# Four gate feature tiles computed during the scan's triangle solution, and output products evicted in thirds

**Trace summary.** One profiled execution on the slowest core, in us unless ns is written; L12 is line 12 of the kernel. 1 busy time (PEld: TensorE's weight loads), 2 busy tenths in 40 slices (PEclk: granted clock), 3 DMA queues, 4 the chain that ended last, 5 costly groups with the idle time before them and its releaser, 6 DMA issues. The chain is left out here.

```text
span 1801.0 us, 21382 instructions
## 1 busy us (share of the span) xinstructions
PE 1543.1 (86%) x8268; PEld 986.5 (55%) x8268; DVE 594.6 (33%) x1207; ACT 385.1 (21%) x851; POOL 222.7 (12%) x353
## 2 busy tenths in 40 slices
PE   6999999578887865899997660879699999999998
PEld 3555669345554533566665550768466666665442
DVE  4110001355554422004366589830441011011233
ACT  4000100455554411101213430423010000000010
POOL 0000000243332332000000220322100000000000
PEclk9999999589999976999998785878699999999999
DMA  9202410240000043111001020002114000000111
GB/s 400 102 0 70 135 57 2 65 161 1 1 2 1 1 142 114 51 47 43 27 24 4 17 106 0 25 24 51 41 54 163 36 35 35 35 35 0 47 70 53
DMA packets 58075, 102.66 MB, mean 57 GB/s; under 512 B 18540, under 2 KB 44533, under 8 KB 53566
## 3 DMA queue, kind: packets, MB, share of 16 engines
q1 hardware_dynamic: 54958, 91.79, 15.1%
q0 software_dynamic: 1824, 5.25, 0.9%
q10 hardware_dynamic: 1200, 4.33, 0.6%
HBM read 88.76 MB, written 16.75 MB: 59 GB/s over the span
## 5 line engine op out<-in xcount | busy, mean ns | idle before, releaser
L47 PE MATMUL ogP<-hT,ow 128*128 128x352 f32 x768 | 232.7, 463 | 10.8 <-DMA oo<-in_w_o 10.8
L47 PE MATMUL gfP<-hT,gw 128*128 128x352 f32 x768 | 229.4, 462 | 5.7 <-DMA gw<-in_w_feat 5.7
L47 PEld LDWEIGHTS ogP<-hT,ow 128*128 128x128 f32 x768 | 147.4, 192 | 94.7 <-DMA oo<-in_w_o 12.3
L47 PEld LDWEIGHTS gfP<-hT,gw 128*128 128x128 f32 x768 | 146.6, 191 | 87.3 <-DMA gw<-in_w_feat 5.9
L47 PE MATMUL frontP<-hT,w 128*128 128x352 f32 x384 | 113.9, 459 | 0.0
L201 PE MATMUL tokP<-xc,hT 128*128 128x404 f32 (+1 forms) x288 | 100.8, 512 | 3.2 <-ACT hT L236 3.2
L47 PEld LDWEIGHTS frontP<-hT,w 128*128 128x128 f32 x384 | 72.9, 190 | 41.1 <-issue 0.7
L795 PE MATMUL sP<-zbT,qT 64*128 64x512 f32 (+3 forms) x384 | 80.6, 527 | 14.3 <-DVE nm L902 10.3
L1913 ACT ACTIVATE sg<-ogP 128x1056 f32<-128x1056 f32 x16 | 16.8, 1051 | 328.3 <-PE ogP L47 328.3
L201 PEld LDWEIGHTS tokP<-xc,hT 128*128 128x128 f32 (+1 forms) x288 | 53.0, 185 | 50.5 <-issue 14.1
L821 PE MATMUL poP<-ppT,kvt 128*64 128x256 f32 x528 | 75.5, 408 | 0.0
(11 more groups left out here) (385 smaller groups left out, 2175.6 us busy)
## 6 DMA issues: line engine op xcount, KB each, us to landing
xc<-in_w_ada SPq DMA_DIRECT2D x4, 2048.0 KB, 19.6
xc<-in_cmp_pool SPq DMA_DIRECT2D x64, 128.0 KB, 2.0
gw<-in_w_feat SPq DMA_DIRECT2D x7, 1024.0 KB, 5.0
ow<-in_w_gm SPq DMA_DIRECT2D x7, 1024.0 KB, 4.9
hT<-in_xT SPq DMA_DIRECT2D x4, 1056.0 KB, 8.1
w<-in_w_feat SPq DMA_DIRECT2D x4, 1024.0 KB, 11.1
at_scratch<-region SPq DMA_DIRECT2D x8, 512.0 KB, 2.8
atr<-at_scratch SPq DMA_DIRECT2D x8, 512.0 KB, 3.3
```

What stands on the lines that cost most here:

```text
L47: mm = pe.matmul(out[:, b, 0:TB], w[:, k, ft * P:(ft + 1) * P], x[:, k, b * TB:(b + 1) * TB], start=(k == 0), stop=(k == KT - 1))
```

**Old kernel.**

| | us |
|---|---|
| median of three runs | 1796.01 |
| lowest, highest | 1792.42, 1796.77 |
| the profiled execution | 1802.72 |
| its span, first to last instruction | 1801.0 |
| PE busy in the span | 1543.1 (86%) |
| DVE, ACT, POOL busy | 594.6, 385.1, 222.7 |
| gate products of the output stage, PE busy | 232.7 |

**Computes.**

```
(q_a, kv_a, ..., z_b, gm) = split(h @ w_in)          # gm: 2 x 1024 features
...
o = lax.scan(step, s0, (qc, kc, u, w, gc, a_intra))  # gated delta, the scan
...
gm_a, gm_b = split(sigmoid(gm), 2)
m = gm_a * (o_a @ w_o_nsa) + gm_b * (o_b @ w_o_gdn)
y = x + gate * (m @ w_out)                           # then a final norm
```

**Patch.** Four of the eight gate tiles of the attention half, those of `f` = 4 to 7 (`NPRE = 4`), are computed in the scan, between `turn_ke(0)` and `level_y32(0)`. Each is done in three chunks of 8 matrix products, 12 chunks in all, over three PSUM banks (5 to 7). The weights (512 KB a tile, the first 128 of each 256 columns) are loaded into the two `atr` buffers, two tiles at the start of the scan and two as the buffers come free. ACT takes the sigmoid of each chunk into free columns of `region`, and SP stores the chunks in a new scratch in HBM, `gate_scratch`. The first two loads of `atr` from `at_scratch` wait for the fill to be over.

In the output stage, the units 8, 10, 12 and 14 have no gate product and no sigmoid; SP loads their gates from the scratch into `sg[0]`, once DVE is done with the unit that used it last, and the weights of that `f` are issued behind that load. In all units the output product is now written third by third (`b` outside, `k` inside), with a semaphore step per third, and DVE multiplies a third at a time.

```diff
+def product_chunk(pe, out, w, x, b):
+    for k in range(KT):
+        mm = pe.matmul(out[:, 0:TB], w[:, k, :], x[:, k, b * TB:(b + 1) * TB], start=(k == 0), stop=(k == KT - 1))
+    return mm
...
+        early = [[cut(5376 + b * TB, TB) for b in range(3)], [cut(6432, TB), cut(6432 + TB, TB), cut(8704, TB)]]
+        FILL = [(g, b) for g in range(NPRE) for b in range(3)]
...   SP, scan
                 for i in range(2):
                     sp.wait_ge(st_a[i], 16 * HB)
+                for g in range(NPRE):
+                    if g + 2 < NPRE:
+                        sp.wait_ge(fill_prod, 3 * (g + 1))
+                        gate_weights(g + 2)
+                    sp.wait_ge(fill_out, 3 * (g + 1))
+                    for b in range(3):
+                        sp.dma_start(gates[g, :, b * TB:(b + 1) * TB], early[g % 2][b]).then_inc(st_a[g % 2], 16)
                 for t in range(QT):
                     if t >= 2:
                         sp.wait_ge(chain_mm, 4 * (t - 2) + 4)
+                    if t < 2:
+                        sp.wait_ge(fill_prod, 3 * (NPRE - 1 + t))
...   PE, scan
                 turn_ke(0)
+                pe.wait_ge(t_out, 4 * QT)
+                pe.wait_ge(dec_part, 3 * QT)
+                for u, (g, b) in enumerate(FILL):
+                    if b == 0:
+                        pe.wait_ge(ld_a[g % 2], 16 * (g // 2 + 1))
+                    if u >= 3:
+                        pe.wait_ge(fill_out, u - 2)
+                    product_chunk(pe, ps[:, 5 + u % 3, :], wf[g % 2], hT, b).then_inc(fill_prod, 1)
+                pe.wait_ge(fill_out, len(FILL))
                 level_y32(0)
...   ACT, scan
                 ke_out(0)
+                for u, (g, b) in enumerate(FILL):
+                    act.wait_ge(fill_prod, u + 1)
+                    if b == 0 and g >= 2:
+                        act.wait_ge(st_a[g % 2], 16 * HB + 48 * (g // 2))
+                    act.activation(early[g % 2][b], ps[:, 5 + u % 3, 0:TB], ACT.Sigmoid).then_inc(fill_out, 1)
+                act.wait_ge(st_a[0], 16 * HB + 48 * NPRE // 2)
                 y32_out(0)
...   before the first copy of the recurrence
+                    if t == 0:
+                        act.wait_ge(st_a[1], 16 * HB + 48 * NPRE // 2)
...   output stage
+        early = lambda u: u % 2 == 0 and u // 2 >= KT - NPRE
+        made = lambda u: sum(not early(v) for v in range(u))
...   SP
-                        sp.wait_ge(o_prod, 2 * (f - 1))
+                        sp.wait_ge(o_prod, 6 * (f - 1))
+                    if early(2 * f):
+                        sp.wait_ge(o_out, 3 * (2 * f - 1))
+                        sp.dma_start(sg[0][:], T["gate_scratch"][f - (KT - NPRE)]).then_inc(ld_early, 16)
...   PE
-                    if u:
-                        pe.wait_ge(g_out, u)
-                    product_features(pe, gP, wg[f % 2], hT, c).then_inc(g_prod, 1)
+                    if not early(u):
+                        if u:
+                            pe.wait_ge(g_out, made(u))
+                        product_features(pe, gP, wg[f % 2], hT, c).then_inc(g_prod, 1)
...
-                    if u:
-                        pe.wait_ge(o_out, u)
-                    for k in range(NJ):
-                        for b in range(3):
+                    for b in range(3):
+                        if u:
+                            pe.wait_ge(o_out, 3 * (u - 1) + b + 1)
+                        for k in range(NJ):
...   DVE
-                    dst...  = oP[:, :, 0:TB] * sg[u % 2]
+                    for b in range(3):
+                        part = slice(b * TB, (b + 1) * TB)
+                        dve.wait_ge(o_prod, 3 * u + b + 1)
+                        dve.tensor_tensor(dst[:, part], oP[:, b, 0:TB], sg[u % 2][:, part], ALU.mult).then_inc(o_out, 1)
```

More of the change, by code:

```diff
@@ L40 @@
 CW = 1083
+NPRE = 4
 def product_features(pe, out, w, x, ft):
@@ L1222, in stage_gdn_scan @@
         keT = [pairs(cut(8192 + n * 512, 512)) for n in range(2)]
+        wf = [a[:].rearrange("p h t -> p (h t)").rearrange("p (k n) -> p k n", k=KT) for a in atr]
+        early = [[cut(5376 + b * TB, TB) for b in range(3)], [cut(6432, TB), cut(6432 + TB, TB), cut(8704, TB)]]
+        FILL = [(g, b) for g in range(NPRE) for b in range(3)]
         kbs = [region[0:NS, n * 512:(n + 1) * 512] for n in range(3)]
@@ L1236, in stage_gdn_scan @@
         atD = nc.dram_tensor("at_scratch", (QT, P, H * P), F32, kind="Internal").ap()
+        hT, gates = T["hT"], T["gate_scratch"]
+        fill_prod, fill_out = sem("fill_prod"), sem("fill_out")
         ld, st_out, clear = sem("sld"), sem("sst_out"), sem("sclear")
@@ L1256, in _, with gate_weights @@
                     sp.dma_start(dst[:], T["in"][name]).then_inc(ld, 16)
+                def gate_weights(g):
+                    src = T["in"]["w_gm"][KT - NPRE + g].rearrange("p (k n) -> p k n", k=KT)[:, :, 0:P]
+                    sp.dma_start(wf[g % 2], src).then_inc(ld_a[g % 2], 16)
+                for g in range(2):
+                    gate_weights(g)
                 for t in range(QT):
@@ L1277, in _ @@
                 sp.wait_ge(st_out, 16 * (2 + 2 * NJ))
+                for i in range(2):
+                    sp.wait_ge(st_a[i], 16 * HB + 48 * NPRE // 2)
             @block.gpsimd
@@ L1466, in outputs @@
                 def outputs(t):
-                    pe.wait_ge(ld_a[t % 2], 16 * (t // 2 + 1))
+                    pe.wait_ge(ld_a[t % 2], 16 * (NPRE // 2 + t // 2 + 1))
                     for h in range(H):
@@ L1831, in stage_output @@
         U = 2 * KT
+        early = lambda u: u % 2 == 0 and u // 2 >= KT - NPRE
+        made = lambda u: sum(not early(v) for v in range(u))
+        ld_early = sem("old_early")
         with nc.Block() as block:
@@ L1891, in _ @@
                         mm.then_inc(gate_prod, 1)
-                    if u:
-                        pe.wait_ge(o_out, u)
                     src = (zaT, zbT)[c]
-                    for k in range(NJ):
-                        for b in range(3):
+                    for b in range(3):
+                        if u:
+                            pe.wait_ge(o_out, 3 * (u - 1) + b + 1)
+                        for k in range(NJ):
                             mm = pe.matmul(oP[:, b, 0:TB], wo[f % 2][:, c, k, :], src[:, k, b * TB:(b + 1) * TB], start=(k == 0), stop=(k == NJ - 1))
-                    mm.then_inc(o_prod, 1)
+                        mm.then_inc(o_prod, 1)
             @block.scalar
@@ L1909, in _ @@
                 for u in range(U):
-                    act.wait_ge(g_prod, u + 1)
+                    if early(u):
+                        continue
+                    act.wait_ge(g_prod, made(u + 1))
                     if u >= 2:
-                        act.wait_ge(o_out, u - 1)
+                        act.wait_ge(o_out, 3 * (u - 1))
                     act.activation(sg[u % 2][:].rearrange("p (b t) -> p b t", b=3), gP[:, :, 0:TB], ACT.Sigmoid).then_inc(g_out, 1)
@@ L1947, in _ @@
                             finish(t)
-                    dve.wait_ge(g_out, u + 1)
-                    dve.wait_ge(o_prod, u + 1)
+                    if early(u):
+                        dve.wait_ge(ld_early, 16 * (f - (KT - NPRE) + 1))
+                    else:
+                        dve.wait_ge(g_out, made(u + 1))
                     if u in (5, 7):
@@ L1954, in _ @@
                     dst = mT[:, f, :] if c == 0 else pr[:]
-                    dve.tensor_tensor(dst.rearrange("p (b t) -> p b t", b=3), oP[:, :, 0:TB], sg[u % 2][:].rearrange("p (b t) -> p b t", b=3), ALU.mult).then_inc(o_out, 1)
+                    for b in range(3):
+                        part = slice(b * TB, (b + 1) * TB)
+                        dve.wait_ge(o_prod, 3 * u + b + 1)
+                        dve.tensor_tensor(dst[:, part], oP[:, b, 0:TB], sg[u % 2][:, part], ALU.mult).then_inc(o_out, 1)
                     if c:
-                        dve.wait_ge(o_out, u + 1)
+                        dve.wait_ge(o_out, 3 * (u + 1))
                         dve.tensor_tensor(mT[:, f, :], mT[:, f, :], pr[:], ALU.add).then_inc(step, 1)
@@ L2027, in build @@
     T = {"in": ins, "out": outs}
+    T["gate_scratch"] = nc.dram_tensor("gate_scratch", (NPRE, P, TOK), F32, kind="Internal").ap()
     with ExitStack() as ctx:
```

**Predicted.** PE was taken as the bound, with a scan hole where it idles; -56.8 + 0.7 - 0.5 - 0.8 = -57.4 us, against the median of 1796.0 giving 1738.6 us, range 1730 to 1748.

**After the run.** Run time went down by 3.2%.

The changed kernel took 1739.51 us (median of four runs, 1736.29 to 1742.74) against 1794.64 us before (1792.42 to 1796.77); ratio 0.968, interval 0.9653 to 0.9708. The forecast was 1738.6. In microseconds the ratio is 57.4 us saved (52 to 62), the medians themselves differ by 55.1, and the sum of the prediction was 57.4. Timed again beside the experiments it took 1741.9 us against 1800.24 (0.9671, 0.9652 to 0.969). The profiled execution took 1742.74 us with a span of 1741.0, where before it was 1802.72 and 1801.0: 60.0 us less.

The account below looks back on a forecast made before the run.

Parts of the forecast that it names:

- The bound, and the hole: PE bounds the output stage without gaps, yet idles 56.76 us in the scan; work moved there is worth its full price.
- The dependence through DVE: Scan: PE's levels after the hole, through DVE, pass a late start on in full, an early one up to 9.07 us.
- Part 1: Output stage: four gate products of 14.20 us leave, with loads hidden behind the unit between; -56.8 us.
- Part 2: Scan's hole: the 12-chunk fill takes 56.8 us, so the first level starts slightly later; +0.7 us, ends 0 and +3.
- Part 3: Scan after the hole: PE comes out at full clock, which soon falls; -0.5 us, ends -5.6 and 0.
- Part 4: Output stage: eviction in thirds shortens only unit 15's tail; -0.8 us, ends -0.84 and +3.
- Rival 1: Kinder clock in levels (5.1 us more), final product (3.1) or mid scan (3.7); any two give about 1730 us; chance 0.13.
- Rival 2: Less kind clock: one more fall in the chain, +3.7, and up to +3 from borders or waits; 1742 to 1748; chance 0.11.
- Rivals 3 and 5: Fill at half clock, 1753 to 1795.4 us; or also held up at each chunk by eviction, 1802 us, the latter's chance 0.01.
- rival 3: Scan: fill runs at half clock, partly or wholly, 1753 to 1795 us; chance shared with Rival 4, 0.05 in part, 0.02 fully.
- Rival 4: Output stage: early units' loads land late and PE waits, 1779 us at 10 us over; chance shared with rival 3, 0.05, 0.02.

Follow-up runs that it names:

- e3: The changed kernel with three gate tiles computed in the scan instead of four; 1752.76 us, ratio 0.9754 to the kernel before.
- e4: The changed kernel with five gate tiles in the scan instead of four, all in the first hole; 1737.38 us, ratio 0.9672 to the kernel before.
- e1: The changed kernel with output products evicted whole instead of in thirds, fill in the scan kept; 1746.0 us, ratio 0.9727 to the kernel before.
- e2: The kernel before with output products in thirds alone, no fill, all 16 gate products in the output stage; 1797.72 us, ratio 1.0.
- e5: The changed kernel with two more dense chunks, results unused, in the second hole where PE waits for DVE; 1735.1 us, ratio 0.9648 to the kernel before.
- e8: The changed kernel with each fill chunk waiting until ACT has emptied the chunk before; 1752.14 us, ratio 0.9739 to the kernel before.
- e6: The changed kernel with a fifth gate tile (three chunks) computed in the second hole; 1723.59 us, ratio 0.9584 to the kernel before.

**Why the prediction was right, step by step.**

**The bound, and the hole.** Right. e3 and e4 measure it from both sides: the fourth tile is worth its 14.2 us within the spread, the fifth nothing that can be measured. (The prediction puts the output stage and the final product into the last nine slices of the earlier trace rows; the stage begins at 1307, so it is the last eleven.) The dependence through DVE was read rightly too. Its wait of 9.07 us became 7.73, because PE's levels came 0.6 us sooner behind the first and DVE's own arithmetic took 0.7 longer; with five tiles it was 24.55. The second hole stayed at 10.55 to 10.58 in all profiles where nothing was put into it.

**Part 1, -56.8.** Right: units of 7.10 us, no wait for gates or weights. The loads of weights landed 5.7 and 7.7 us after issue (before: 4.9 and 5.8) and those of the gates in 3.3, within the 8 us that I estimated and far within 21.3 (DMA issues of the output stage: KB each, median us to landing):

```profile
ow<-in_w_gm SPq DMA_DIRECT2D x7, 1024.0 KB, 5.7
...
oo<-in_w_o SPq DMA_DIRECT2D x7, 512.0 KB, 7.7
sg<-gate_scratch SPq DMA_DIRECT2D x4, 528.0 KB, 3.3
```

What was left unsaid is what the thirds do for this term. I counted an early unit's bank as empty for 4.7 us, which is so only with thirds, and then gave the thirds 0.8 us as all their worth. e1 and e2 show the split: 6.0 us with early units, nothing that can be measured without them. The sum was right, the account of it by parts was not. From the first gate product to the end of unit 15 the stage took 354.9 us before and 298.1 after, 56.7 less.

**Part 2, +0.7.** The spacing (4.73 us a chunk), ACT's late start (1075.93, forecast 1075.4) and a sigmoid of 352 columns (0.46 us, forecast 0.45) came as worked out. The first level was 0.87 us later by its distance from the transposition. That it came so near the 0.7 is partly luck, for the step behind it failed: I let DVE end where it had ended. Its first set of inverses took 55.81 us (1070.39 to 1126.20) where it had taken 54.98 (1069.83 to 1124.81). With three tiles it took 55.49. The transpositions show it best: four of them took 7.84 us with the fill beside them and 7.66 without (7.66 in e3, whose fill had ended by then). The second hole of e5 has only PE's chunks, with no transfer and no ACT of their own, and its last three took 6.68 us against 6.56, its four before them 7.88 against 7.81 in the changed kernel. The end of the first set before, then e5's second hole:

```profile
1110.56 7.66 DVE L1732 STREAM_TRANSPOSE lt<-region 32x1024 f32<-32x1024 f32 x4
1118.25 6.56 DVE L1734 STREAM_TRANSPOSE region<-region 32x1024 f32<-32x1024 f32 x3
```

```profile
1181.17 6.68 DVE L1786 STREAM_TRANSPOSE region<-region 32x1024 f32<-32x1024 f32 x3
```

So dense PE work slowed DVE's transpositions by 1 to 2%, in each profile that has it. The three groups of them make 0.45 us of the 0.83, and DVE's products most of the rest. It hardly cost anything, because the last sigmoid was due within 0.2 us of it.

**Part 3, -0.5.** From the first level to ACT's first copy of the recurrence it was 12.61 us before (1124.93 to 1137.54) and 11.98 after (1126.35 to 1138.33): -0.63. The clock fell during the thin levels, as I took it. What the clock costs there is not fixed: the step from tile 0's level to tile 1's took 15.31 us before and 14.62 after, but 13.27 in e1, where the clock was back up by 1137 and not by 1140.

**Part 4, -0.8.** The gap shrank from 3.19 to 2.39 us, as forecast. DVE's piece took 0.52 us, not 0.45. The clock over the gap gave 3.0 us more in the profiled execution. Measured terms: -56.8 + 0.9 - 0.6 - 0.8 - 3.0 = -60.3, and the span went down by 60.0. The rest is spread elsewhere: the transposition came 0.55 us later (1068.06, before 1067.51), before the fill begins, and 0.2 came back before the output stage.

**The rivals.** Rival 1 came in one of its parts (the final product's clock), which is why the profiled execution is 2.6 us below the 1745.3 of the sum. I did not count on this, so the mechanism was right and the clock's share was left out. Rival 2 did not come: no border and no wait for a third cost anything, and no fall was added. Its price for a fall in mid chain, 3.7 us, was too low: the windows of the earlier trace rows were read only to 1235, and the step with the fall is 17.4 us against 12.6 without, 4.8. Rivals 3 and 5 are answered by the windows and by e8. The Trainium skill, TensorE: Matmul & The Clock Gate, "A second HAM failure mode: psum-queue depth-cycling", was named as speaking for rival 3. Neither the fill, whose groups follow without a gap, nor e8, whose groups have a gap at every bank change, showed a swing. Rival 4 is answered by the idle-free early units. The 0.9 us between forecast and median is closer than this measurement can tell: the profiled executions differ by 60.0, the medians by 55.1, and the runs spread over 4.4 us before and 6.5 after.

**What the medians can carry.** The fall of the clock in the middle of the recurrence (0.76 and 0.50 over 1225 to 1235) is in some profiles and not in others. The step from tile 6's level to tile 7's took 17.4 us before, in the changed kernel both times, in e2, e3 and e8, and 12.6 in e1, e4, e5 and e6. Here it is in the changed kernel and in e4 (PE's timeline, levels of tiles 6 and 7):

```profile
1222.43 0.69 PE L1425 MATMUL psA<-region,lt 32*32 32x32 f32 x32
...
1239.85 0.69 PE L1425 MATMUL psA<-region,lt 32*32 32x32 f32 x32
```

```profile
1236.04 0.69 PE L1426 MATMUL psA<-region,lt 32*32 32x32 f32 x32
1248.66 0.69 PE L1426 MATMUL psA<-region,lt 32*32 32x32 f32 x32
```

Between them lie 4.8 us, about the width of the changed kernel's runs (1736 and 1742). I put the spread of the runs down to this, but that is argued: the changed kernel has two traces, both with the fall, every other kernel one. What the record adds is that the runs do differ in clock: the mean granted clock was 0.924 and 0.925 in the two runs at 1742 us, and 0.929 and 0.928 in the two at 1736. It also means that e4's 2 us below the changed kernel, more than half of e5's lead and part of e6's may be this fall being absent, and not the work put in the holes.

**What to carry to other kernels.**

Here a hole of the bound engine was worth its length, to within a microsecond, since the work put there depends on nothing in it: measure the hole from the timeline, cut the work to its size, and ask who ends the hole and whether a late start behind it is passed on. Two edits that look separate can need each other; cost the second (here the eviction in thirds) in the program that the first one makes. When a wait has two sources, compare their ends by the timeline, since the row names only one.

**What the runs showed of the hardware that I had not expected.**

- Dense PE work (128x352, at 1.00) slowed DVE's 32x32 transpositions by 1 to 2%: at the end of the first set 7.84 to 7.86 us for four in place of 7.66 with PE idle, and 6.67 to 6.71 for three in place of 6.56. The six 1024-column products of the first set took 11.60 us together in place of 11.35, 2% more, and the sums (128x1024) were unchanged at 1.22. That the products' part comes from PE alone is not shown, as ACT and transfers ran beside them too.
- A stop of 2.98 us between dense groups left the clock at 1.00 (e8). One of 2.39 us ahead of the final product cost 1.7 us of clock in e2 and nothing in the changed kernel, and one of 3.19 us cost 3.0 us before the change and nothing in e1. The length of a stop alone did not tell whether the clock fell.
- The clock fell to 0.50 with PE busy, too: within 2 us behind the second hole in e5, some 8 us behind it in e6, and in the middle of the recurrence in six of ten profiles.
